# A two-layer decoder step whose state-space tables are made during the first layer's input projection

### Which function is being tuned?

```python
# layer 0: z = rms(h) @ w_in_even (1024 x 4608); attention, retention; @ w_out_even; experts
# layer 1, per group g, state p, channel c:
dt  = exp(log_dt)[:, None]
a   = exp(lr * dt) * (cos(li * dt) + 1j * sin(li * dt))       # 64 x 64 complex
co  = (a - 1) / (lr + 1j * li)
bb  = co[..., None] * b                                       # 64 x 64 x 16 complex
x_t = a * x_(t-1) + einsum('gpc,gc->gp', bb, u_t)             # state, u = rms(h)
y_t = real(einsum('gcp,gp->gc', c, x_t)) + d_skip * u_t
out = glu(gelu(y) @ w_glu + b_glu)
# experts: every token goes to 2 of 32; silu(x @ w13[:, :512]) * (x @ w13[:, 512:]) @ w2
```

### Which lines change?

The powers are now made by VectorE at the beginning of the input projection, ahead of its first copy, from `lam` and `dt` in a layout that the host has turned. GpSimd makes `fs` and `cs` from them in 8 lots, two ahead of the rotary embedding and six behind it, and writes each lot to DRAM. The weights' ring of the projection has 3 slots in place of 4. In the experts of layer 0, as soon as slots of the ring are free for good, the tables are loaded back into them. The norm, preparing and scan phases of layer 1 become one phase, which begins with turning `fs`; the chunks' sorting and the copies out of PSUM are divided anew among ScalarE, VectorE and GpSimd. The memory of the ring is kept through both layers, and the last two blocks of `w_glu` are loaded in the S5 phase.

```diff
+class S5Weights:
+    def vector(self, dve):
+        dve.wait_ge(self.loaded, 16)
+        exp("dt", lam[:, 2])
+        do("x", "lr", "dt", ALU.mult)
...
+        exp("mag", v["x"])
+        dve.wait_ge(self.e2, 2)
...
+        dve.sem_inc(self.ready, 1)
...
+    def lot(self, pool, n):
+        pool.wait_ge(self.raw_in[n % 2], 16 * (n // 2 + 1))
+        own.inc(G.tensor_tensor(t0, base(0), power(self.wr, 0), ALU.mult))
+        own.do(G.tensor_tensor(t1, base(1), power(self.wi, 0), ALU.mult))
+        if n:
+            pool.wait_ge(self.fs_out, 16 * n)
+        own.do(G.tensor_tensor(self.fs.rearrange("p (g s c) -> p s c g", g=GL, s=CH), t0, t1, ALU.add))
+        pool.dma_start(self.k.d["s5_fs"][:, n * 1024:(n + 1) * 1024], self.fs).then_inc(self.fs_out, 16)
+        own.inc(G.tensor_tensor(t0, base(2), power(self.ar, 1), ALU.mult))
+        own.do(G.tensor_tensor(t1, base(3), power(self.ai, 1), ALU.mult))
+        if n:
+            pool.wait_ge(self.cs_out, 16 * n)
+        own.inc(G.tensor_tensor(self.cs[:, :, 0, :].rearrange("p g c -> p c g"), raw[:, 2],
+                                self.ar[:, 0, g].unsqueeze(1).broadcast_to([P, C5, GL]), ALU.mult))
+        own.do(G.tensor_tensor(self.cs[:, :, 1:, :].rearrange("p g s c -> p s c g"), t0, t1, ALU.add))
+        if n + 2 < LOTS5:
+            self.raw_load(pool, n + 2)
+        pool.dma_start(self.k.d["s5_cs"][:, n * 1152:(n + 1) * 1152], self.cs[:].rearrange("p g s c -> p (g s c)")).then_inc(self.cs_out, 16)
...
-    NB, SLOTS_IN = 384, 4
+    NB, SLOTS_IN = 384, 3
...
             @block.gpsimd
             def _(pool):
 
                 own = Own(pool, S["pool"])
+                weights.gpsimd_first(pool)
                 pool.wait_ge(tables, 48)
                 z_there(pool, VA)
...
                     pool.sem_inc(S["roped"], 1)
+                weights.gpsimd_rest(pool)
...
+                    if n == 0:
+                        weights.scalar(act)
...
+                weights.vector(dve)
                 dve.wait_ge(tables, 48)
                 for n in range(BLOCKS):
...
+                def load_s5(sp, y_done):
+                    sp.wait_ge(y_done, NE - 2)
+                    sp.dma_start(flat[:, 24576:33792], k.d["s5_cs"]).then_inc(tables_in, 16)
+                    sp.wait_ge(y_done, NE - 1)
+                    sp.dma_start(flat[:, 0:8192], k.d["s5_fs"]).then_inc(tables_in, 16)
+
+                experts_phase(k, 0, route, ring, place, load_s5)
+                s5_phase(k, place, arena, tables_in, zT, ins["norm1"][1], rows, glu)
```

More of the change, by code:

```diff
@@ L161, in sem @@
             return ctx.enter_context(self.nc.semaphore(name))
+        self.w5_raw = [sem(f"w5_raw{b}") for b in range(2)]
+        self.w5_out = [sem("w5_" + n) for n in ("fs_out", "cs_out", "a8_out")]
         self.ring_ready = [[sem(f"ring_ready{li}{r}") for r in range(RING)] for li in range(2)]
@@ L337, in in_proj_phases @@
         tables = k.sem("turn_tables")
+        weights = S5Weights(k, ctx, mix, spare)
         def ahead(sp):
+            weights.load(sp)
             for r in range(SLOTS_IN):
@@ L1436, in choose, with experts_phase @@
         own.inc(V.tensor_copy(route["cnt"][:], self.turn[:, 0, 0:NE]))
-def experts_phase(k, li, route, ring, place):
+def experts_phase(k, li, route, ring, place, after=None):
     nc = k.nc
@@ L1445, in experts_phase @@
     xn = place.xn
+    spare = [ring.slot(UNITS * (NE - 1) + what) for what in range(UNITS)]
     with k.phase() as ctx:
@@ L1851, in _ @@
                 more(dve, step)
[L1854 to L1910, removed]
@@ L2147, in s5_scan_phase @@
+        s0 = flat[:, 36352:36864]
+        xn = place.xn
+        free = place.all[:, KC * NTOK:]
         fin = free[:, 0:576].rearrange("p (n g) -> p n g", g=G5)
@@ L2158, in s5_scan_phase @@
-        swapped, icc_ok, kk_ps, kk_ok = (k.sem("q_" + n) for n in "swapped icc_ok kk_ps kk_ok".split())
-        own_ps, own_ok, states = (k.sem("q_" + n) for n in "own_ps own_ok states".split())
-        cross, cross_ok, y_ps, y_ok = (k.sem("q_" + n) for n in "cross cross_ok y_ps y_ok".split())
-        fin_ok, fin_ps, fout_ok, out_s = (k.sem("q_" + n) for n in "fin_ok fin_ps fout_ok out".split())
+        fout = free[0:G5, 1408:1408 + (NSEQ + 1) * P].rearrange("g (n p) -> g n p", p=P)
+        NC2 = G5 * NCH
@@ new lines, in s5_phase @@
+        cc = sb("cc", [P, 2 * NC2])
+        u = cc[:, 0:NC2].rearrange("p (g q) -> p g q", q=NCH)
+        b0 = cc[:, NC2:NC2 + G5 * C5].rearrange("p (g c) -> p g c", c=C5)
+        cv = cc[:].rearrange("p (a g q) -> p a g q", a=2, q=NCH)
+        a8, dcol, sw, dd = sb("a8", [P, 2, G5]), sb("dcol", [P, KC]), sb("sw", [P, P]), sb("dd", [P, KC, 64])
+        ss, ms, rstd = sb("ss", [P, 4]), sb("ms", [P, 4]), sb("rstd", [P, 4])
+        ps = k.ps(ctx, "s5_ps", [P, 8, 512])
+        names = ("gained small_in cleared squared inverted rooted normed stored chunks b0_ok turned back_a back_v sorted u_turned u_copied_a u_copied_v "
+                 "x_turned x_copied own pool_own padded skip contrib cc_ok_a cc_ok_v swapped icc_ok s0_ps s0_ok kk_ps kk_ok own_ps own_ok "
+                 "states cross cross_ok y_ps y_ok fin_ok fin_ps fout_ok out_s").split()
@@ L2165, in lot @@
+        q = {n: k.sem("q_" + n) for n in names}
+        FS_DVE = (5, 7, 9, 11, 13, 15)
+        SORTS = {"act": (0, 1, 2), "dve": (3, 4), "pool": (5, 6, 7)}
         def lot(b):
             return 12 * b * NCH, min(12, G5 - 12 * b) * NCH
-        def power(eng, own, out, base, j, buf, g):
-            n = g.stop - g.start
-            t = [prod[:, buf + i, :, g] for i in range(2)]
-            for i, a in enumerate((s["ar"], s["ai"])):
-                own.inc(eng.tensor_tensor(t[i], base[:, i, :, g], a[:, j, g].unsqueeze(1).broadcast_to([P, C5, n]), ALU.mult))
-            own.sync()
-            own.do(eng.tensor_tensor(out[:, g].rearrange("p g c -> p c g"), t[0], t[1], ALU.add))
@@ L2178, in powers, with sort @@
-        def powers(eng, own, buf, tokens, steps, fs_sem, cs_sem):
-            for quarter in range(4):
-                for i in tokens:
-                    power(eng, own, fs[:, :, i, :], s["pb"], CH - 1 - i, buf, slice(quarter * G5 // 4, (quarter + 1) * G5 // 4))
-                eng.sem_inc(fs_sem, 1)
-            for j in steps:
-                power(eng, own, s["cs"][:, :, j, :], s["pc"], j, buf, slice(0, G5))
-            eng.sem_inc(cs_sem, 1)
+        def sort(copy, i):
+            copy(xg.rearrange("q (g s c) -> q g s c", s=CH, c=C5)[:, :, CH - 1 - i, :],
+                 xc[:, i * D:(i + 1) * D].rearrange("q (g c) -> q g c", c=C5)).then_inc(q["sorted"], 1)
@@ new lines, in fs_back, with fs_there, both_there @@
+        def fs_back(eng, copy, m, done):
+            eng.wait_ge(q["turned"], m + 1)
+            copy(fs[:, 512 * m:512 * (m + 1)], ps[:, m % 2, :]).then_inc(q[done], 1)
+        def fs_there(pe, m):
+            by_dve = len([n for n in FS_DVE if n <= m])
+            pe.wait_ge(q["back_a"], m + 1 - by_dve)
+            if by_dve:
+                pe.wait_ge(q["back_v"], by_dve)
+        def both_there(pe, name, m):
+            pe.wait_ge(q[name + "_a"], m // 2 + 1)
+            if m:
+                pe.wait_ge(q[name + "_v"], (m + 1) // 2)
@@ L2189, in _ @@
             def _(sp):
-                sp.wait_ge(own_ps, KC)
+                sp.dma_start(g_all, gain.partition_broadcast(P)).then_inc(q["gained"], 16)
+                sp.dma_start(a8[:].rearrange("p a g -> p (a g)"), k.d["s5_a8"]).then_inc(q["small_in"], 16)
+                sp.dma_start(sw[:], k.c["swap"]).then_inc(q["small_in"], 16)
+                sp.dma_start(s0, k.i["s5_state"]).then_inc(q["small_in"], 16)
+                sp.dma_start(dcol[:], k.i["s5_d"][0].rearrange("(c p) -> p c", p=P), allow_slow_non_contiguous=True
+                             ).then_inc(q["small_in"], 16)
+                for t in range(TILES):
+                    sp.wait_ge(q["normed"], t + 1)
+                    sp.dma_start(rows[t], xn[0:ROWS[t], t, :]).then_inc(q["stored"], 16)
+                sp.wait_ge(q["stored"], 16 * TILES)
+                sp.dma_start(xc, k.d["xn"].rearrange("(q s) d -> q (s d)", s=CH)).then_inc(q["chunks"], 16)
+                sp.wait_ge(q["own_ps"], KC)
                 for n in range(2):
+                    load_glu(k, glu, sp, n)
+                sp.wait_ge(q["cross"], 16)
+                sp.wait_ge(q["fin_ok"], 1)
+                for n in range(2, 4):
                     load_glu(k, glu, sp, n)
@@ L2196, in _ @@
             def _(pool):
-                own = Own(pool, pool_s)
-                powers(G, own, 0, (5, 6), (6, 7, 8), fs_g, cs_g)
+                own = Own(pool, q["pool_own"])
+                pool.wait_ge(tables_in, 32)
+                G.tensor_copy(b0, fs.rearrange("p (g s c) -> p g s c", s=CH, c=C5)[:, :, 0, :]).then_inc(q["b0_ok"], 1)
+                pool.wait_ge(q["small_in"], 64)
```

(143 more changed lines are left out.)

551 lines of the change are left out of this document (247 added, 304 removed).

### What does the profiler show before the change?

How to read it: one execution, slowest core, us unless ns; L and a number is a source line. 1 busy time by engine, 2 the same in 40 slices (tenths; PEclk the granted TensorE clock), 3 DMA queues, 4 the chain that set the end, 5 groups by cost and what they waited for, 6 DMA issues and landing times. The chain is left out here.

```text
span 1626.3 us, 26390 instructions
## 1 busy us (share of the span) xinstructions
PE 1254.6 (77%) x11391; PEld 733.0 (45%) x11391; DVE 576.6 (35%) x1362; ACT 234.6 (14%) x488; POOL 78.5 (5%) x96
## 2 busy tenths in 40 slices
PE   7999887978887877867656347996888776886764
PEld 4555673335544434434325236643644443543431
DVE  1024556042332322321238999125233232132122
ACT  1010212010111001001024123302011100010001
POOL 0100102000000000000002900000000000000000
PEclk9999878986999879888875578897699998698886
DMA  7422352953999999999942002482399999999993
GB/s 241 155 78 78 116 183 91 383 224 154 425 425 425 427 426 426 426 426 424 428 147 60 1 1 86 171 366 103 142 427 426 425 427 424 427 425 426 426 427 146
DMA packets 70142, 465.21 MB, mean 286 GB/s; under 512 B 14940, under 2 KB 32604, under 8 KB 44764
## 3 DMA queue, kind: packets, MB, share of 16 engines
q1 hardware_dynamic: 67572, 461.57, 69.7%
q10 hardware_dynamic: 2448, 1.87, 0.4%
HBM read 456.70 MB, written 6.72 MB: 285 GB/s over the span
## 5 line engine op out<-in xcount | busy, mean ns | idle before, releaser
L1499 PE MATMUL gu<-ring,xgT_e 128*32 128x256 f32 x3456 | 247.9, 441 | 92.6 <-DMA ring<-in_moe_w 91.0
L1499 PEld LDWEIGHTS gu<-ring,xgT_e 128*32 128x32 f32 x3456 | 123.6, 125 | 210.4 <-issue 81.6
L1523 PE MATMUL xps<-pick_e,token_rows 128*128 128x128 f32 (+1 forms) x768 | 156.0, 339 | 5.3 <-DVEq L1711 5.3
L1786 DVE TENSOR_TENSOR hid_e<-gu,act_g_e 64x256 f32<-64x256 f32 x64 | 38.3, 598 | 321.0 <-ACT act_g_e L1683 319.7
L1523 PEld LDWEIGHTS xps<-pick_e,token_rows 128*128 128x128 f32 (+1 forms) x768 | 119.0, 212 | 45.6 <-issue 16.1
L1515 PE MATMUL yps<-ring,hidT_e 128*32 128x256 f32 x1376 | 106.4, 461 | 31.8 <-DVE hidT_e L1792 21.6
L465 PE MATMUL z_ps<-win_ring,xT 128*128 128x384 f32 x384 | 127.5, 488 | 0.8 <-PEq L235 0.8
L465 PEld LDWEIGHTS z_ps<-win_ring,xT 128*128 128x128 f32 x384 | 71.6, 190 | 49.3 <-issue 2.7
L1796 DVE COPY token_rows<-yps 32x256 f32<-32x256 f32 x64 | 26.6, 415 | 171.4 <-PE yps L1515 171.4
L1507 PE MATMUL hps<-ident,hid_e 32*64 32x32 f32 x1024 | 44.3, 227 | 45.7 <-DVE hid_e L1786 45.7
L1515 PEld LDWEIGHTS yps<-ring,hidT_e 128*32 128x32 f32 x1376 | 49.1, 126 | 66.7 <-DVE hidT_e L1792 36.4
(11 more groups left out here) (399 smaller groups left out, 1494.9 us busy)
## 6 DMA issues: line engine op xcount, KB each, us to landing
ring<-in_moe_w SPq DMA_DIRECT2D x151, 2048.0 KB, 39.0
wg_first<-in_moe_w SPq DMA_DIRECT2D x21, 2048.0 KB, 36.9
wg_rest<-in_moe_w SPq DMA_DIRECT2D x20, 2048.0 KB, 40.2
win_ring<-in_w_in_even SPq DMA_DIRECT2D x12, 1536.0 KB, 10.7
ring<-in_w_out_even SPq DMA_DIRECT2D x4, 1536.0 KB, 11.5
wg_first<-in_s_w_glu SPq DMA_DIRECT2D x2, 2048.0 KB, 10.3
wg_rest<-in_s_w_glu SPq DMA_DIRECT2D x2, 2048.0 KB, 14.3
kv<-in_cache_k SPq DMA_DIRECT2D x8, 256.0 KB, 3.4
```

The costliest lines, as they stand in the source:

```text
L1499: last = nc.tensor.matmul(out[STRIP[q], 0:WIDE], x[:, c, :], units[half][:, at:at + WIDE], start=c == 0, stop=c == KC - 1)
L1523: last = nc.tensor.matmul(xps[:].rearrange("p a b -> p (a b)")[:, c * n:(c + 1) * n], xn[0:r, t, c * P:(c + 1) * P], rows_of[0:r, t, 0:n], ...
L1786: V.tensor_tensor(by_turn(hid[HI, :]), columns(gu[b % 2][HI, 0:WIDE]), columns(act_g[HI, :]), ALU.mult).then_inc(hidden, 1)
```

### How long did it take before?

| stretch, us | what runs | TensorE | VectorE | GpSimd | clock | DMA |
|---|---|---|---|---|---|---|
| 80 to 120 | input projection | 40.00 | 7.65 | 0.00 | 1.00 | 0.24 |
| 120 to 160 | input projection | 40.00 | 16.44 | 0.00 | 1.00 | 0.24 |
| 160 to 200 | its end, mixer | 35.78 | 25.04 | 4.29 | 0.89 | 0.27 |
| 380 to 780 | experts of layer 0 | 314.22 | 107.45 | 0.00 | 0.88 | 0.98 |
| 860 to 900 | S5, preparing | 18.96 | 33.88 | 15.45 | 0.50 | 0.11 |
| 900 to 920 | S5, tables | 7.10 | 19.51 | 18.84 | 0.50 | 0.00 |
| 920 to 940 | S5, tables | 9.56 | 19.61 | 18.79 | 0.59 | 0.00 |
| 940 to 980 | S5, tables, scan begins | 22.74 | 36.24 | 0.76 | 0.68 | 0.00 |
| 1140 to 1610 | experts of layer 1 | 369.29 | 125.97 | 0.00 | 0.84 | 0.92 |

### What did the forecast say?

The prediction took VectorE to set the pace in layer 1 before the scan, with DMA idle. From 1629.9 us, 71 given back there and 27 paid in the projection made 1586 us, range 1564 to 1608 us, 8 times in 10.

### Faster or slower?

The edit saved 3.1% of the run time.

The changed kernel takes 1578.49 us (median of 4 runs, 1571.87 to 1581.96) against 1629.05 us for the kernel before (median of 4, 1627.34 to 1630.24). The ratio is 0.9686, with a 95% interval of 0.9652 to 0.972: 50.6 us faster. The profiled execution after took 1581.96 us, the slowest of its four, with a span of 1580.2 us; against the span before, 1626.3 us, that is 46.1 us less.

What follows compares the result with a forecast made beforehand.

Steps and rivals of the forecast that it cites:

- Layer 1 gives back 71 us: Layer 1, norm to scan: with the tables in memory about 62 us remain of 132.7, giving back about 71 us.
- The powers hold VectorE's first copies and stall TensorE by 7 us: Start of the input projection: VectorE's powers, some 30 us, delay its first copies and stall TensorE by about 7 us.
- GpSimd takes VectorE along: Input projection: beside GpSimd's table operations, the first tile's rotation on VectorE takes about 30 us in place of 4.5.
- The projection ends 27 us late: Input projection: it ends at about 214 us in place of 187.1, 27 us late.
- The scan and what follows stay as they are: Layer 1, from the scan on: no change in time.
- Loading the tables costs little: Loading 8.9 MB back takes about 21 us of DMA behind the last weights, under the last expert and the norm.

### Why was the prediction right?

The forecast was 1586 us with a range of 1564 to 1608, as the sum of 71 us given back in layer 1 and 27 us paid in the input projection. Measured were 1578.49 us. The main cause of the gain is that VectorE and GpSimd no longer make the state-space tables in front of the scan: from layer 1's norm to the scan's first step there were 132.7 us before and 61.5 us after, 71.2 us less. With only the table making taken out of the kernel before, that stretch was 83.1 us and the kernel 1582.15 us, against 1632.12 for the kernel before beside it. Of what came back, the projection took 19.7 us, and the main cause of that is that GpSimd's operations held VectorE's.

**Layer 1 gives back 71 us.** Right: 62 us were estimated for what remains in front of the scan, and 61.5 measured. That it agrees so closely is luck in part. Turning `fs` and the contributions took 10.9 and 12.0 us, not 14.8 and 14.0, so the rest, which the forecast did not divide, took 5.4 us more than it allowed; and the same stretch took 63.1 and 63.0 us in two runs of the changed kernel whose tables were zeros. That 49.5 of the 71.2 us are the tables is shown by the kernel before with them left out. The forecast had the powers and the tables set the pace through VectorE; for the powers that is wrong. Their chain of some 100 small operations is no part of the gain by itself: with it left out too, the stretch was 85.4 us. So the remaining 21.7 us belong to what else went when three phases became one: TensorE's 256 turns of the parameters (14.4 us), ScalarE's copies behind them, two barriers and the new division of the copies. How these 21.7 us divide was not tried.

**The powers hold VectorE's first copies and stall TensorE by 7 us.** Wrong. With GpSimd's arithmetic left out and the powers kept, the projection's end moved by 0.7 us in all. VectorE's chain ran from 16.81 to 43.84 us, 27 us where some 30 were forecast; TensorE filled both pairs of PSUM banks with its first two blocks in the meantime and went on at 44.33 us without a wait that the profile names.

**GpSimd takes VectorE along.** Right in kind: the first tile's rotation, 12 operations, took 25.9 us (146.68 to 172.59) where 30 were forecast and 4.5 were needed before; the attention's next step on VectorE waited behind it, and TensorE 8.3 us for that step. The Trainium skill, "SBUF — State Buffer", section "Who interferes with whom", says that a VectorE instruction with two SBUF inputs contends with a GpSimd instruction that reads SBUF, and not with one that only writes it. The traces agree on both counts: four rotation multiplications took 8.61 and 13.38 us beside GpSimd's table operations, and 1.43 us beside memsets that kept GpSimd as busy. The copies out of PSUM kept to 0.56 us beside either.

**The projection ends 27 us late.** The mechanism was right and the size too large: 19.7 us, the mixer starting at 208.70 us in place of 189.03. Its main cause is the hold on VectorE's two-input operations. From the first softmax to the mixer the changed kernel took 107.7 us in place of 91.0, 16.7 us more, and with GpSimd's arithmetic left out it took 91.0 again. With memsets of nearly the same length in its place, the way from the first softmax to the last copy was 89.0 us, as before. Of the remaining 3.0 us, 0.7 are the rotary embedding, which waits for two lots (it begins at 78.85 us in place of 69.68); 2.2 were there before GpSimd's first table operation. Those I put down to no part of the change: three executions with the old projection reached the same point at 42.10, 42.97 and 45.37 us, the changed kernel at 44.33. Without the 7 us for the powers the forecast leaves some 20 us for GpSimd, against these 17.4: the term that was mis-sized is the powers'. GpSimd's length held nothing at the end of the phase, since its last write was issued at 189.52 us. Without the hold it would have counted: with the memsets the mixer started at 198.03 us, and some 3 us of that were a wait after VectorE's last copy, with GpSimd the last at work.

**The scan and what follows stay as they are.** The scan did, at 40.1 us in both. What follows it took 32.1 us in place of 25.7. In the new order the final states are turned, copied and stored after the outputs: ScalarE issues the four stores from 987.08 us on, and the gated unit begins at 991.98; before, they were issued from 1032.95 on and lay under the work that ended at 1039.8. TensorE's timeline has its wait there, 6.08 us after and 2.16 before:

```profile
991.98 8.60 PE L2458 MATMUL glu_ps<-arena,token_rows 128*128 128x512 f32 x15 [6.08 <-PEq L2143]
```

```profile
1040.11 29.88 PE L2444 MATMUL glu_ps<-wg_first,token_rows 128*128 128x512 f32 x64 [2.16 <-PEq L2187]
```

In the two runs of the changed kernel with zero tables the same stretch took 30.6 and 30.7 us, so some 5 us of the 6.4 come back each time. That this order is the cause of most of the 6.4 us is read from the traces and was not tried.

**Loading the tables costs little.** Right, though they came later than "under the last expert and the norm" has it. The second, issued at 834.00 us, was there at 866.36, 8 us into the stage, and the norm's gain, issued at 858.26 us, was used at 867.74, after a wait of 4.4 us on the way to the chunks' round trip. In the two runs of the changed kernel with zero tables that wait was 0.8 us, and the stretch was not shorter but 1.5 us longer; TensorE's granted clock in the 34 us before the scan was 0.52 there, against 0.67 in the last 28 us of the changed kernel's. So what the wait costs in the whole is not shown. The estimate of 62 us held with it included.

By the profiled spans the kernel became 46.1 us shorter where 44 were forecast: the projection cost 7.3 us less than forecast, and the end of layer 1's state-space phase, for which nothing was forecast, took 6.4 us of that back. That these two nearly cancel is luck. The medians differ by 50.6 us, since the profiled execution (1581.96 us) was the slowest of its four.

### What carries over to other kernels?

Work that sets the pace in front of a serial step, on a chip that is otherwise idle, is worth its length there when it moves to a stage that another engine bounds. The price is not the busy share of the engine that takes it: look for the operations in the new stage that must share something with the moved ones. Here GpSimd's long operations with inputs in SBUF held VectorE's operations with two inputs in SBUF, so that a multiplication of 0.36 us took 2.0 to 3.3 us on average. They did not hold VectorE's copies out of PSUM (0.56 us) nor its reductions with one input (1.22 us), so such work is the better neighbour for them; that was not tried. And before crediting a chain of small operations with a cost, ask what runs beside it: here leaving 100 of them out gave nothing.

### What did the runs show that I had not expected?

When both engines want to read, GpSimd goes on almost undisturbed and VectorE pays: GpSimd's operation of 1024 elements took 2.37 us alone and 2.35 to 2.55 us beside the rotation (3.26 once, beside the softmax's subtraction), while single multiplications of 256 elements on VectorE took up to 5.3 us, as long as two of GpSimd's and more. I had counted on one of GpSimd's for each, as in the table making of the kernel before, where the two engines moved in step.

GpSimd's issue of a DMA takes it 0.53 to 0.61 us each, with two or three to a lot of 17 us, and in the gap at 155.30 us VectorE ran at full speed: 0.43 and 0.42 us for its additions at 155.32 and 155.66.
